# A smaller routing table ahead of expert 0, and w_lo chunks placed around the routing chain

## The edit

The routing table that the loop uses has 32 columns, one for each expert's first block: the one-hot of a pair's place (0 to 127) is compared with `pos` itself, so a pair at place 128 or more matches nothing, and is multiplied with `row_of` (expert by pair number). The table of all blocks, with `blk`, `slot`, `blk_is` and both one-hots, is made inside the branch of further blocks. The one-hots are made in four parts of 4 matmuls each in place of two parts of 8 with two operations each. `place_high(0, 0)` moves ahead of the last tile's `x1T` copies; `place_low(0, 0)` moves between the routing of the first three tiles and that of the fourth, `place_low(0, 1)` stays behind `gather_begun`, and `place_low(0, 2)` goes behind the two `xe_low`.

```diff
         onehot_s = at("onehot_s", [P, TT * TOPK, P], F32R, C0)
-        onehot_c = at("onehot_c", [P, TT * TOPK, P], F32R, D1)
-        unused = at("unused", [P, P], F32, C0 + 19456)
+        unused = at("unused", [P, E], F32, C0 + 19456)
         logits = at("logits", [P, TT, E], F32, C0 + 20992)
...
-        blk_is = at("blk_is", [P, TT * TOPK, NB], F32, C0 + 22016)
-        row_of = at("row_of", [P, TT, TOPK, E], F32, C0 + 8192)
+        row_of = at("row_of", [P, TT * TOPK, E], F32R, C0 + 8192)
...
+        chosen_x = at("chosen_x", [P, TT, TOPK, E], F32, A0 + 43008)
+        row_of_x = at("row_of_x", [P, TT, TOPK, E], F32, A0 + 45056)
+        blk_is = at("blk_is", [P, TT * TOPK, NB], F32, A0 + 47104)
+        unused_x = at("unused_x", [P, P], F32, A0 + 47616)
+        onehot_x = at("onehot_x", [P, TT * TOPK, P], F32R, D1 + 8192)
+        onehot_c = at("onehot_c", [P, TT * TOPK, P], F32R, D1 + 16384)
...
-        HALF = TT * TOPK // 2
-
-        def block_rows(eng, i):
-
-            n = slice(i * HALF, i * HALF + HALF)
-            shape = [P, HALF, E, NB]
-            return eng.tensor_tensor(onehot_c[:, n, :].rearrange("p n (e b) -> p n e b", b=NB),
-                                     row_of[:, :, :, :].rearrange("p t k e -> p (t k) e")[:, n, :].unsqueeze(3).to_broadcast(shape),
-                                     blk_is[:, n, :].unsqueeze(2).to_broadcast(shape), ALU.mult)
+        PART = 4
...
             for n in range(TT * TOPK):
-                if n % HALF == 0:
-                    pe.wait_ge(onehot_ready, n // HALF + 1)
-                last = pe.matmul(bank[6][:, 0:P], onehot_s[:, n, :], onehot_c[:, n, :], start=n == 0, stop=n == TT * TOPK - 1)
+                if n % PART == 0:
+                    pe.wait_ge(onehot_ready, n // PART + 1)
+                last = pe.matmul(bank[6][:, 0:E], onehot_s[:, n, :], row_of[:, n, :], start=n == 0, stop=n == TT * TOPK - 1)
             last.then_inc(onehot_used, 1)
...
             with pe.If(n > 0):
+                pe.wait_ge(extra_hot, 1)
+                for m in range(TT * TOPK):
+                    last = pe.matmul(bank[6][:, 0:P], onehot_x[:, m, :], onehot_c[:, m, :], start=m == 0,
+                                     stop=m == TT * TOPK - 1)
+                last.then_inc(extra_table, 1)
                 with pe.Fori(0, MAX_EXTRA) as j:
...
             root(0)
             for t in range(TT):
+                if t == TT - 1:
+                    act_e.wait_ge(used, N_MIX)
+                    place_high(0, 0)
                 for h in range(2):
                     act_e.wait_ge(x1T_done, 2 * t + h + 1)
                     A(x1T[:, 4 * h:4 * h + 4, t * P:(t + 1) * P], bank[4 + h][:, :].rearrange("p (k n) -> p k n", k=4),
                       ACT.Copy).then_inc(x1T_read, 1)
                 if t < TT - 1:
                     root(t + 1)
-            act_e.wait_ge(used, N_MIX)
-            place_high(0, 0)
             place_high(0, 1)
...
@@ -1442,37 +1445,30 @@
                 with nc.allow_low_precision(reason="sums of zeros and at most one one"):
                     dve.tensor_reduce(hits[:, tiles, :], chosen[:, tiles, :, :].rearrange("p t k e -> p t e k"), AX.X, ALU.add)\
                        .then_inc(hits_ready, 1)
+                if i == 0:
+                    place_low(0, 0)
             TTO(exp4[:, :, :], top_v[:, :, 0:TOPK], top_v[:, :, 0:1].to_broadcast([P, TT, TOPK]), ALU.subtract)\
                 .then_inc(top_ready, 1)
             rows = row_id.rearrange("p (k t) -> p t k", t=TT).unsqueeze(3).to_broadcast([P, TT, TOPK, E])
-            TTO(row_of[:, :, :, :], chosen[:, :, :, :], rows, ALU.mult)
+            TTO(row_of[:, :, :].rearrange("p (t k) e -> p t k e", t=TT), chosen[:, :, :, :], rows, ALU.mult)
 
             dve.wait_ge(pos_done, 1)
             link(TTO(places_of[:, :, :, :], chosen[:, :, :, :],
                      bank[5][:, 0:TT * E].rearrange("p (t e) -> p t e", t=TT).unsqueeze(2).to_broadcast([P, TT, TOPK, E]),
                      ALU.mult))
             link(dve.tensor_reduce(pos[:, :], places_of[:, :, :, :].rearrange("p t k e -> p (t k) e"), AX.X, ALU.add))
-            link(TS(blk[:, :], pos[:, :], float(P), None, ALU.is_ge))
-            for b in (2, 3):
-                link(STT(blk[:, :], pos[:, :], float(b * P), blk[:, :], ALU.is_ge, ALU.add))
-            STT(slot[:, :], blk[:, :], -float(P), pos[:, :], ALU.mult, ALU.add).then_inc(slot_ready, 1)
-            TTO(blk_is[:, :, :], iota[:, 0:NB].unsqueeze(1).to_broadcast([P, TT * TOPK, NB]),
-                blk[:, :].unsqueeze(2).to_broadcast([P, TT * TOPK, NB]), ALU.is_equal).then_inc(slot_ready, 1)
-            dve.wait_ge(slot_ready, 2)
-
-            for i in range(2):
-                n = slice(i * HALF, i * HALF + HALF)
-                shape = [P, HALF, P]
-                TTO(onehot_s[:, n, :], iota.unsqueeze(1).to_broadcast(shape), slot[:, n].unsqueeze(2).to_broadcast(shape),
-                    ALU.is_equal)
-                block_rows(dve, i).then_inc(onehot_ready, 1)
+            for i in range(TT * TOPK // PART):
+                n = slice(i * PART, i * PART + PART)
+                shape = [P, PART, P]
+                TTO(onehot_s[:, n, :], iota.unsqueeze(1).to_broadcast(shape), pos[:, n].unsqueeze(2).to_broadcast(shape),
+                    ALU.is_equal).then_inc(onehot_ready, 1)
             dve.wait_ge(counted, 1)
             link(dve.tensor_copy(counts[:, :], bank[7][0:1, 0:E]))
 
             dve.wait_ge(onehot_used, 1)
-            link(TS(unused[:, :], bank[6][:, 0:P], 0.0, pad_id, ALU.is_equal, ALU.mult))
-            link(STT(pair_ix[:, :], bank[6][:, 0:P], -1.0, unused[:, :], ALU.add, ALU.add))
-            TS(row_ix[:, :], pair_ix[:, :], 2, None, ALU.logical_shift_right).then_inc(route_ready, 1)
+            link(TS(unused[:, :], bank[6][:, 0:E], 0.0, pad_id, ALU.is_equal, ALU.mult))
+            link(STT(pair_ix[:, 0:E], bank[6][:, 0:E], -1.0, unused[:, :], ALU.add, ALU.add))
+            TS(row_ix[:, 0:E], pair_ix[:, 0:E], 2, None, ALU.logical_shift_right).then_inc(route_ready, 1)
...
             dve.wait_ge(gather_begun, 1)
-            for m in range(3):
-                place_low(0, m)
+            place_low(0, 1)
...
             for h in range(2):
                 dve.wait_ge(first.tr_hi, h + 1)
                 xe_low(first, h, bank[7 - h])
+            place_low(0, 2)
             place_low(0, 3)
             turns_of(dve, turn)
             dve.wait_ge(gates_out, 16)
-            dve.tensor_copy(gate_w[:, 0, 0:1], row_ix[:, (E - 1) * NB:(E - 1) * NB + 1]).then_inc(token_step, 1)
...
                 dve.wait_ge(extra_in, 16)
+                dve.wait_ge(first.gix, E)
+                dve.wait_ge(first.pix, E)
+                dve.wait_ge(first.six, E - 1)
+                elink(TTO(chosen_x[:, :, :, :], iota[:, 0:E].unsqueeze(1).unsqueeze(1).to_broadcast([P, TT, TOPK, E]),
+                          ix_f[:, :, :].unsqueeze(3).to_broadcast([P, TT, TOPK, E]), ALU.is_equal))
+                elink(TTO(row_of_x[:, :, :, :], chosen_x[:, :, :, :], rows, ALU.mult))
+                elink(TS(blk[:, :], pos[:, :], float(P), None, ALU.is_ge))
+                for b in (2, 3):
+                    elink(STT(blk[:, :], pos[:, :], float(b * P), blk[:, :], ALU.is_ge, ALU.add))
+                elink(STT(slot[:, :], blk[:, :], -float(P), pos[:, :], ALU.mult, ALU.add))
+                elink(TTO(blk_is[:, :, :], iota[:, 0:NB].unsqueeze(1).to_broadcast([P, TT * TOPK, NB]),
+                          blk[:, :].unsqueeze(2).to_broadcast([P, TT * TOPK, NB]), ALU.is_equal))
+                shape = [P, TT * TOPK, P]
+                TTO(onehot_x[:, :, :], iota.unsqueeze(1).to_broadcast(shape), slot[:, :].unsqueeze(2).to_broadcast(shape),
+                    ALU.is_equal)
+                shape = [P, TT * TOPK, E, NB]
+                TTO(onehot_c[:, :, :].rearrange("p n (e b) -> p n e b", b=NB),
+                    row_of_x[:, :, :, :].rearrange("p t k e -> p (t k) e").unsqueeze(3).to_broadcast(shape),
+                    blk_is[:, :, :].unsqueeze(2).to_broadcast(shape), ALU.mult).then_inc(extra_hot, 1)
+                dve.wait_ge(extra_table, 1)
+                elink(TS(unused_x[:, :], bank[6][:, 0:P], 0.0, pad_id, ALU.is_equal, ALU.mult))
+                elink(STT(pair_ix[:, :], bank[6][:, 0:P], -1.0, unused_x[:, :], ALU.add, ALU.add))
+                elink(TS(row_ix[:, :], pair_ix[:, :], 2, None, ALU.logical_shift_right))
                 elink(TTO(extra_on[:, :].rearrange("p (e b) -> p e b", b=NB), counts[:, :].unsqueeze(2).to_broadcast([1, E, NB]),
...
                 if not last_one:
                     pool.wait_ge(first.tr, 2 if start else e * 4 + 1)
-                    gather(first, e + 2, (e + 1) * NB)
+                    gather(first, e + 2, e + 1)
                 if start:
...
                 pool.wait_ge(first.y_copied, e)
-                add_rows(first, e, (e - 1) * NB)
```

(8 more changed lines are left out.)

## The program it belongs to

```python
x = layer_norm(ALPHA * x + mixer(x), ln1_g, ln1_b)          # (512, 1024)
logits = x @ w_router + b_router                            # (512, 32)
top_v, top_i = lax.top_k(logits, 4)
gates = softmax(top_v)
# every (token, choice) pair goes to its expert, in blocks of 128 rows
def expert_block(xb, e):
    h = xb @ w_gu[e] + b_gu[e]                              # 1024 -> 2048
    gate = minimum(h[:, 0::2], 7.0)
    upv = clip(h[:, 1::2], -7.0, 7.0)
    return ((upv + 1.0) * (gate * sigmoid(1.702 * gate))) @ w_dn[e] + b_dn[e]
f = sum over a token's 4 experts of gate * its row of expert_block
x = layer_norm(ALPHA * x + f, ln2_g, ln2_b)
```

## Where the time went without the edit

| | us |
|---|---|
| median of 3 runs | 1635.35 (1632.88 to 1637.71) |
| profiled execution, its own time | 1636.8 |
| profiled execution, its span | 1635.0 |
| TensorE busy | 1568.4 (96%) |
| VectorE busy | 1335.7 (82%) |
| ScalarE busy | 1027.8 (63%) |
| GpSimd busy | 402.6 (25%) |
| mean granted TensorE clock | 0.983 |
| chain that ended last | PE 88%, DVE 6%, ACT 3%, issue 1%, DMA 1% |

### Its profile

One profiled execution on the slowest core, in us unless ns is written; L12 is line 12 of the kernel. 1 busy time (PEld: TensorE's weight loads), 2 busy tenths in 40 slices (PEclk: granted clock), 3 DMA queues, 4 the chain that ended last, 5 costly groups with the idle time before them and its releaser, 6 DMA issues.

```text
span 1635.0 us, 22378 instructions
## 1 busy us (share of the span) xinstructions
PE 1568.4 (96%) x7488; PEld 1253.7 (77%) x7488; DVE 1335.7 (82%) x1155; ACT 1027.8 (63%) x895; POOL 402.6 (25%) x310
## 2 busy tenths in 40 slices
PE   7899999999959999999999999999999999999996
PEld 5677666887747888888888888888888888888883
DVE  4653333546569999999999999999999999999996
ACT  4433334232237777777777777777777777777771
POOL 3000000000013432223442223443222443222330
PEclk9999999999869999999999999999999999999998
DMA  8122011235359999999999999999999999999953
GB/s 302 54 76 77 30 49 52 103 103 217 144 238 368 403 396 395 389 385 378 377 371 381 385 388 383 367 376 379 383 382 385 376 377 374 385 383 385 377 178 120
DMA packets 76400, 477.04 MB, mean 292 GB/s; under 512 B 12744, under 2 KB 14232, under 8 KB 23320
## 3 DMA queue, kind: packets, MB, share of 16 engines
q1 hardware_dynamic: 66136, 451.81, 70.5%
q0 software_dynamic: 10224, 24.68, 6.4%
HBM read 463.78 MB, written 23.67 MB: 298 GB/s over the span
## 4 chain that ended last, share of the span: by engine, by line
PE 88%; DVE 6%; ACT 3%; issue 1%; DMA 1%; SPq 0%; POOL 0%; ACTq 0%; POOLq 0%; DVEq 0%
PE bank L824 15%; PE bank L826 14%; PE bank L828 14%; PE bank L838 7%; PE bank L841 7%; PE bank L839 7%; PE bank L573 5%; PE bank L575 5%; PE bank L574 5%; PE bank L578 4%; PE bank L715 1%; PE bank L691 1%; ACT w_hi L983 1%; PE bank L813 1%; DVE w_lo L1422 1%
## 5 line engine op out<-in xcount | busy, mean ns | idle before, releaser
L1422 DVE TENSOR_TENSOR w_lo<-raw,w_hi 128x2048 fp32r<-128x2048 f32 x384 | 865.6, 2286 | 45.6 <-ACT w_hi L1121 44.4
L1121 ACT ACTIVATE w_hi<-raw 128x2048 fp32r<-128x2048 f32 x384 | 731.5, 1914 | 112.4 <-PE bank L828 106.3
L824 PE MATMUL bank<-w_hi,xe_hi 128*128 128x512 f32 x1024 | 412.8, 403 | 1.8 <-DVE w_lo L1422 1.8
L826 PE MATMUL bank<-w_lo,xe_hi 128*128 128x512 f32 x1024 | 400.8, 391 | 0.0
L828 PE MATMUL bank<-w_hi,xe_lo 128*128 128x512 f32 x1024 | 316.7, 390 | 0.0
L824 PEld LDWEIGHTS bank<-w_hi,xe_hi 128*128 128x128 f32 x1024 | 192.9, 188 | 52.4 <-issue 16.1
L1674 POOL COPY six_now<-row_ix 128x1 int32 (+1 forms) x31 | 64.1, 2066 | 661.4 <-ACT y_sb L1158 661.4
L828 PEld LDWEIGHTS bank<-w_hi,xe_lo 128*128 128x128 f32 x1024 | 192.8, 188 | 42.0
L826 PEld LDWEIGHTS bank<-w_lo,xe_hi 128*128 128x128 f32 x1024 | 193.2, 189 | 36.2
L838 PE MATMUL bank<-w_hi,aT_hi 128*128 128x512 f32 x512 | 200.0, 391 | 1.5 <-DVE aT_lo L1496 1.5
L839 PE MATMUL bank<-w_lo,aT_hi 128*128 128x512 f32 x512 | 199.7, 390 | 0.0
(11 more groups left out here) (230 smaller groups left out, 1830.2 us busy)
## 6 DMA issues: line engine op xcount, KB each, us to landing
raw<-in_wexp SPq DMA_DIRECT2D x384, 1024.0 KB, 7.8
raw<-in_wmix SPq DMA_DIRECT2D x29, 1024.0 KB, 4.8
bias_row<-bias_scratch SPq DMA_DIRECT2D x192, 3.0 KB
xT_in<-in_xT SPq DMA_DIRECT2D x4, 512.0 KB, 7.4
x<-in_x SPq DMA_DIRECT2D x1, 2048.0 KB, 7.8
x_scratch<-x SPq DMA_DIRECT2D x4, 512.0 KB, 5.7
end_x<-acc_scratch SPq DMA_DIRECT2D x4, 512.0 KB, 4.9
out<-ln_t SPq DMA_DIRECT2D x4, 512.0 KB, 2.6
```

What stands on the lines that cost most here:

```text
L824: pe.matmul(banks[b][:, :], xe_hi[:, k, :], w_hi[s][:, cols[b]], start=half == 1 and k == 0, stop=False)
L826: pe.matmul(banks[b][:, :], xe_hi[:, k, :], w_lo[s][:, cols[b]], start=False, stop=False)
L1121: A(w_hi[j % 4][:, :], raw[j][:, :], ACT.Copy).then_inc(first.hi, 1)
L1422: TTO(w_lo[j % 4][:, :], raw[j][:, :], w_hi[j % 4][:, :].bitcast(F32), ALU.subtract)\
```

## Measured

The kernel needs nearly the same time, 0.36% less.

| | before | after |
|---|---|---|
| median of 8 runs each, us | 1635.98 (1632.88 to 1637.71) | 1629.78 (1627.87 to 1631.60) |
| profiled execution's span, us | 1635.0 | 1627.4 |
| mean granted TensorE clock of the span | 0.983 | 0.986 |
| TensorE busy, us | 1568.4 | 1565.8 |
| VectorE busy, us | 1335.7 | 1332.8 |

The ratio of after to before is 0.9964, with a 95% interval of 0.9955 to 0.9973: about 5.9 us faster, 6.2 by the two medians. The profiled pair differs by 7.6 us.

What follows compares the result with a forecast made beforehand. A serial chain before expert 0, then nearly always busy TensorE, bounds the kernel. Savings of 4.65 us up to the gather and 2.0 behind it sum to 6.6, plus up to 1 from the clock: 1628.5 us, range 1625.0 to 1632.0.

Steps and rivals of the forecast that it cites:

- That a microsecond saved here reaches the end: Chain before expert 0's first gate/up matmul: TensorE is nearly always busy afterwards, so each microsecond saved should reach the end.
- The block and slot operations: Before the gather, from 451.67 to the first one-hot at 452.64: these operations leave the path, saving 0.97 us.
- One-hots and table matmuls: Before the gather: four half-size one-hot operations save 2.3 us; four exposed matmuls with fewer columns, not eight, save 1.2.
- the forecast's reading: Table stage: VectorE's last one-hot part sets the end; with two parts, indices within 0.2 us of the kernel after.
- The index operations on fewer columns: Before the gather: three index operations on 32 columns instead of 128 give back about 0.2 us.
- The w_lo behind the gather: After the gather: xe_lo's 1.97 us wait for three w_lo goes, with one in the gather's shadow; 2.0 us saved.
- That chunks 2 and 3 could be split while TensorE works on chunks 0 and 1: Expert 0's start: splitting fits while TensorE works at half clock, some 5 us per chunk; no stall.
- The w_lo of chunk 0 in the slot before the second logits: Routing: this w_lo takes 2.24 us in VectorE's 2.29 us idle time, so it costs 0 to 0.1 us.
- The clock rising sooner because TensorE idles less: Gather to expert 0: less idle time may raise TensorE's clock a little sooner, up to 1 us more saved.
- The forecast's worse case for the clock: Expert 0's start: the clock rises no sooner in absolute time than before, so only some 3.5 us would remain.
- The rival in which the clock would hold at half through four more chunks: After the gather: 48 matmuls lose about 0.2 us each, 9.6 us against 6.6 saved, 1638.3 us; slower given 0.04.

## Afterwards

### Why the prediction was right in time and direction, and which steps missed

**The outcome and its main cause.** The kernel became about 5.9 us faster (ratio 0.9964, interval 0.9955 to 0.9973; 1629.78 us, forecast 1628.5 in a range of 1625.0 to 1632.0). The cause is a shorter serial chain ahead of expert 0's first matmuls, its bias matmuls. Counted from the last residual operation on VectorE, a point ahead of everything that was changed, they start after 27.42 us instead of 32.72, 5.30 us sooner. Of these, 3.52 us come because the row indices are ready sooner (19.24 against 22.76), and 1.78 us because no w_lo holds `xe_lo` any more (from indices to bias matmuls 8.18 us against 9.96). Each half was also run alone. The small table without the placement took 0.9986 of the time before (0.9977 to 0.9995), and its bias matmuls came 3.52 us sooner. The placement without the small table took 0.9984 (0.9975 to 0.9993), and its bias matmuls came 2.06 us sooner, 1.88 of them behind the indices. By these ratios the halves are worth 2.3 and 2.6 us, 4.9 together against 5.9, which the intervals allow; the 5.30 us traced lies inside the interval of the whole change too (4.4 to 7.4 us).

The forecast added up 6.6 us for this chain and up to 1 us for the clock; the chain gave 5.3. That the forecast time came within 1.3 us of the measured one is in part luck, since the largest step was priced 1.2 us too high and the clock was counted for a reason that did not hold.

**That a microsecond saved here reaches the end: right, to a few hundredths.** The time from expert 0's chunk 6 to the last w_hi of the chain was between 1109.44 and 1109.47 us in all six kernels profiled. TensorE waits 3.5 us in all of that stretch, before and after, and starting it sooner moved everything behind it by the same amount. The DMA engines' share there (1.00 to 1.01 up to 1300 us, 0.93 to 0.94 behind that) did not take any of it back.

**The block and slot operations, forecast 0.97 us: right.** From the end of `pos` to the first one-hot it was 0.99 us with five small operations in it; now it is 0.02 us.

**One-hots and table matmuls, forecast 3.5 us, measured 2.31: this step missed.** It held that VectorE's four parts (2.4 us) would set the end, with four short matmuls of about 0.8 us behind the last. In the trace the four parts take 2.42 us as forecast, but the 16 matmuls take 3.61 us and start behind the first part, so they are the longer stream. A matmul with 32 columns took 0.226 us, hardly less than one with 128 columns (1.99 us for eight, 0.249 each), both at a granted clock of 0.50 (1.2 GHz). The columns fell to a quarter and the time by a tenth. The rows beside it are those of the weight loads, in the kernel before and after:

```profile
457.33 1.78 PEld L803 LDWEIGHTS bank<-onehot_c,onehot_s 128*128 128x128 f32 x8 [0.49 <-DVE onehot_c L429]
```

```profile
452.24 3.49 PEld L800 LDWEIGHTS bank<-row_of,onehot_s 128*128 128x128 f32 x16 [2.28 <-DVE onehot_s L1463]
```

Sixteen loads of the 128-column one-hot fill 3.49 of the 3.61 us, 0.22 us each, the same as before: the narrow operand is the streamed one, and the loaded one kept its width. The Trainium skill, TensorE: Matmul & The Clock Gate, section LDWEIGHTS, says that a weight load's time goes by the columns that are loaded. By that rule narrowing the streamed operand leaves the loads as they are, and the trace agrees in kind (0.22 us a load at 32 and at 128 streamed columns). Its figure would give 0.11 us a load as an estimate; here the rows show 0.22, and they decide.

Two more readings point at the loads. At the same clock a 512-column matmul of expert 0 took 0.43 us, so in proportion 32 columns stream in about 0.03 us and 128 in about 0.11 (estimates), both below the 0.22 us of a load. And ten bf16 matmuls of 32 streamed columns, each with its own 128-column load, took 0.45 us together at a granted clock of 0.50, so it is not the short matmul as such that takes 0.22:

```profile
449.51 0.45 PE L791 MATMUL bank<-hits,cst_b 128*128 128x32 bf16 x10 [1.75 <-DVE hits L1446]
```

The price also stood in the kernel before, where the router's 16 matmuls stream 32 columns with a 128-column load each and take 0.226 us apiece at a granted clock of 0.50:

```profile
444.33 3.62 PE L771 MATMUL bank<-w_r,x1T 128*128 128x32 f32 x16 [0.69 <-ACT x1T L1131]
```

That the loads bind was read from the traces, not tested by narrowing the loaded operand. That the stream of matmuls sets the end was tested: with the one-hots made in two parts of eight, not four parts of four, the indices came 0.53 us later behind the first one-hot's start, the delay of the first part, and not within 0.2 us as the forecast's reading would have it.

**The index operations on fewer columns, forecast 0.2 us: right.** From the first of the three to the end of the last it was 0.95 us and is 0.71.

**The w_lo behind the gather, forecast 2.0 us: right in mechanism, 1.8 in size.** The forecast was that `xe_lo` would no longer wait for three w_lo, and it doesn't. Two small terms were left out: `xe_lo` takes 0.70 us on the chain, behind idle time, where it took 0.61 right behind another VectorE operation, and from the indices to the transposes of the gathered rows it took 5.67 us against 5.60. That chunks 2 and 3 could be split while TensorE works on chunks 0 and 1 held: no stall there.

**The w_lo of chunk 0 in the slot before the second logits, forecast at a cost of 0 to 0.1 us: right for the profiled kernel, but the move was not needed.** With that w_lo alone put back behind the gather, ahead of chunk 1's, expert 0 started 0.05 us later than in the kernel after, since two w_lo end 0.40 us before the first `xe_hi`. In the two profiled executions in which the transposes ahead of the slot ran at a granted clock of 1.00 (1.32 us against 1.97), the w_lo in the slot held the logits by about 0.5 us.

**The clock rising sooner because TensorE idles less, forecast up to 1 us: the size appeared, the reason fell.** In the profiled pair the full rate (2.4 GHz) came 3.86 us behind the first bias matmul instead of 5.71, which gave 0.7 us. TensorE had idled 0.56 us ahead of that matmul instead of 2.41. But with the same 0.56 us the full rate came 6.03 us behind it in the kernel with the placement alone, 5.95 in the one with the one-hots in two parts and 3.89 in the one with the w_lo of chunk 0 put back; with the small table alone it idled 2.31 us, and the full rate came 4.74 us behind. Idle time ahead does not order these, and with one profile of each kernel nothing here shows what does. The time and the mean granted clock also differ between executions of one kernel: of 21 of the kernel before, the three at 0.987 took 1632.99 to 1633.23 us and the one at 0.980 took 1637.59. The Trainium skill, TensorE: Matmul & The Clock Gate, section What's actually happening, says that the point of the rise differs from run to run of the same kernel. By that rule the 0.7 us can be chance; the spread of these executions agrees, but it doesn't show at which point of a kernel they part. So the 0.7 us is not counted as a gain of the change, and whether the change moves the rise on average stays open. The forecast's worse case for the clock, that it would rise no sooner than before and leave only 3.5 us, did not come up in the profiled pair: from the last residual the rise came after 31.28 us instead of 38.43.

The 1.4 us by which the closing stage was shorter in the profiled pair (42.5 against 43.9 us from the last w_hi to the end) is likewise a matter of the clock, which had a mean of 1.00 from 1595 to 1612 us after and of 0.90 before. The six kernels show 42.5 us three times and 43.9 to 44.1 three times. The three long ones are the kernel before, the placement alone and the one-hots in two parts, the same three in which the clock at expert 0 rose latest (5.71 to 6.03 us). So the two parts of the pair's difference go together, and what was changed does not sort them: the kernel with two parts has the small table and the placement both. The first of its long matmuls took 0.79 us before, and behind it came several of 0.43; after, it took 0.50 us and then 0.23. The two together (0.7 and 1.4 us), with 0.2 from ahead of the residual, are why the profiled pair differs by 7.6 us where 5.3 were traced to the change.

The rival in which the clock would hold at half through four more chunks, for 1638.3 us, did not come up.

### What to carry to other kernels

In a chain of small matmuls, price each by a row of the trace for a matmul with the same loaded operand and type, not by its streamed columns. Then ask which stream is longer, the producer's parts or the matmuls; cutting the producer's work finely pays only for the first part. Behind a gather, put on the other engines only as much as ends before the gathered rows come; here two 2.2 us operations fitted (0.40 us to spare) and the third was on the path. What is saved in a serial stage ahead of a loop that one engine fills arrives at the end in full. But two single profiles also differ by 1 to 2 us in when the clock falls and rises, so a stage is compared from a fixed point near it.

### What the runs showed of the hardware

- A table matmul with 32 streamed columns took 0.226 us and one with 128 took 0.249 us at a granted clock of 0.50, each with its own 128-column fp32r load of about 0.22 us; ten bf16 matmuls with 32 streamed columns and 128-column loads took 0.45 us together at the same clock.
- The rise of the granted clock from 1.2 to 2.4 GHz came 3.9 to 6.0 us behind the start of the same stream of matmuls in six kernels, and not in the order of the idle time ahead of it.
- The stretch from expert 0's chunk 6 to the last w_hi repeated to 0.03 us (1109.44 to 1109.47) over six programs; what differed between their profiles lay ahead of it or in the closing stage.
